# Halves of the unnormed activations for both layer-embedding gates, and a reordered mixer, routing and tail, in a two-layer Hawk / short-conv hybrid

## The chip, the cores and the metric

The kernel runs on one core of a Trainium2 chip. The metric is device time in microseconds, the median of several runs of one program. TensorE multiplies, VectorE and ScalarE do elementwise work, GpSimd a few small things, and SyncE issues most of the transfers from memory. Each engine works its own queue in order; engines wait for one another on semaphores.

## The reference

One inference step of two layers for 264 tokens (256 of a prompt, 8 samples), model width 1024. Everything is float32.

```python
for i in range(2):
    n = rms_norm(h, norm_mix[i]);  z = n @ w_in[i]            # 1024 x 7168, seven sections
    xa, ya, xb, g_post, g_pre, m_a, m_b = split(z)
    ua = causal_dwconv(xa, width 4) + conv_a_b
    ha = rg_lru(ua, block-diagonal gates of 16 heads)           # sigmoid gates and a scan over tokens
    out_a = (ha * gelu(ya)) @ w_a_out[i]
    ub = causal_dwconv(g_pre * xb, width 3)
    out_b = (g_post * ub) @ w_b_out[i]
    h = h + (sigmoid(m_a) * out_a + sigmoid(m_b) * out_b) @ w_o[i]
    n2 = rms_norm(h, norm_ffn[i])
    h = h + (swiglu(n2), d_ff 3072, if i == 0 else top-2-of-8 experts, d_ff 1536)
    h = h + sigmoid(rms_norm(h, norm_ple[i]) @ w_ple_gate[i]) * (p[i] @ w_ple_proj[i])   # layer embedding
return rms_norm(h, final_norm), the recurrent and convolution states
```

## The kernel before

**Tiling.** Activations lie channel-major: 128 partitions, 8 chunks of channels, 264 tokens. Weights are streamed once, in units of 1 MB (128 x 2048 float32, which is 256 output columns for all 8 chunks of input). SyncE loads a unit into one of four raw slots. ScalarE makes its fp16 high half (`hi`, L986), VectorE the low half (`lo`, L1431), and TensorE multiplies each 128 x 128 block in three fp16 products with halves of the activations (high·high, high·low, low·high): 48 matmuls of 264 columns in a unit (L546 to L548). Unit n adds up in one pair of four accumulators, by the parity of n, so it waits until unit n−2 has been copied out by ScalarE (`evac`, L1030), besides its own two halves. `hi(n + LEAD)` and `lo(n + LEAD)`, LEAD = 3, stand in the queues of ScalarE and VectorE among the work on unit n; their places in the code are what sets the order.

**Stages.** Each layer's mixer has 40 units: seven sections of four (x_lru, gelu branch, and so on), then w_a_out, w_b_out and w_o. Layer 0 goes on with an FFN (24 units of gate and up, 12 of down), a layer embedding (its projection, 32 f32 matmuls at L712, and four gate units), then the mixer of layer 1, routing, eight experts (12 gate/up units of 96 token slots each, with a one-hot matrix that gathers the tokens at L844; six down pieces in f32 at L914; a scatter of the results back to the tokens), the second layer embedding, the final norm, and transposes to the output at L962. The 32 f32 matmuls of the recurrent gates (L690) follow the twelfth unit of a mixer.

**Early matrices.** The first matrix behind a norm doesn't wait for it in the mixers and in the FFN: TensorE multiplies halves of h times the norm's weight (`hx`, made chunk by chunk as h is finished, `hx_high` on ScalarE and `hx_low` on VectorE, L1472; `early_unit`, L567 and L568), the per-token factor rstd is multiplied into the product later (L1657 in the mixer), and the sum of squares (L616 on TensorE) and `norm` (reciprocal at L1530, then the normed x at L1551 and L1544) run meanwhile. In the x_lru loop of a mixer VectorE does for each of the four units: scaling by rstd (L1657), a `lo` (L1658), the convolution's other taps (L1567); ScalarE copies the unit out, and does the convolution's first tap from the scaled result (`first_tap`, L1138). Units from the fifth on use the normed x. The two layer-embedding gates are ordinary matrices: statistics over all of h (L627), normed x, then the matrix; ScalarE takes the tanh straight out of the accumulator, VectorE multiplies with the projection and adds to h (L1836, L1840).

**Start-up.** x and all small rows (gains, taps, states) come in by token, and TensorE turns them (L650, L662), x in two parts with the small rows in between.

**Routing and tail.** An expert has 96 slots. For more tokens than that there is a second pass behind a branch: PE, ACT, DVE and GpSimd read a flag from memory right after routing, ahead of the first gather, and take the branch or not. After the last expert TensorE finishes its down product, scatters it, does the projection, and the last gate waits for the norm.

Of the kernel before, what the change touches and what calls it, by code (L numbers as in the profile page):

```python
# [91 lines left out]
def program(nc, a, o):  # L92

    ctx = ExitStack()
    with ctx:
# [17 lines left out]
        g16 = sb("g16", [P, C, LAYERS + 1])  # L113
# [50 lines left out]
        d_slot += [x[:].rearrange("p c t -> p (c t)")[:, 0:UNIT] for x in (xa, ub)]  # L164
        sq = sa
        hx = ga
# [8 lines left out]
        yrows = w1_flat[:, 0:3 * D].rearrange("p (t n) -> p t n", t=3)  # L175
# [57 lines left out]
        h_out, h_ready, g16_ready = sem("h_out"), sem("h_ready"), sem("g16_ready")  # L233
        hx_hi, hx_lo = sem("hx_hi"), sem("hx_lo")
        xa_scaled, tap_ready, g_scaled, t_ready = sem("xa_scaled"), sem("tap_ready"), sem("g_scaled"), sem("t_ready")
        tile_mm, tile_out = sem("tile_mm"), sem("tile_out")
# [14 lines left out]
        sp_ye, sp_sc, sp_h, sp_pass = sem("sp_ye"), sem("sp_sc"), sem("sp_h"), sem("sp_pass")  # L251
        y_out, old_out = sem("y_out"), sem("old_out")
# [9 lines left out]
        AX_VEC = 2  # L262
# [3 lines left out]
        for l in range(LAYERS):  # L266
# [5 lines left out]
            if l == 1:  # L272
                AX_LGT = at + 1
                AX_LOGITS = AX_LGT + 1
                AX_MASK = AX_LOGITS + 2 + 1
                AX_POS = AX_MASK + 3 + 1
                AX_ROUTED = at = AX_POS + 1
            AX_NORM.append(at + 1)
            AX_PLE.append(AX_NORM[-1] + C)
            at = AX_PLE[-1]  # L280
        AX_NORM.append(at + 1)
        AX_OUT = AX_NORM[-1]

# [4 lines left out]
        def _(sp):  # L288
# [24 lines left out]

            def mixer(l):
# [28 lines left out]
            dn = a["moe_w_dn"][0].rearrange("e (c p) m -> p e c m", p=P)  # L343

            def load_gu(j):
# [7 lines left out]
                elif j == SLOTS + 1:  # L353
                    sp.wait_ge(xn_ready, 4 * 5)
# [5 lines left out]

            def load_dn(i):

                e, g = i // DN_U, i % DN_U
                if i < 2:
                    sp.wait_ge(xm_ready, 8)
                elif i == 2:
                    sp.wait_ge(aux_full, AX_ROUTED)
                elif i < D_SLOTS:
                    sp.wait_ge(fill_full[0], 1)
                else:  # L370
                    sp.wait_ge(dn_mm, i - D_SLOTS + 1)
                sp.dma_start(d_slot[i % D_SLOTS].rearrange("p (c m) -> p c m", c=2),
# [1749 lines left out]
```

## Time and profile before

| | |
|---|---|
| runs | 1192.95 us median of 3 (1192.92 to 1193.67) |
| profiled execution | 1193.82 us, of which 1192.1 us are its span |
| granted TensorE clock, mean | 0.987 of full speed |
| busy | TensorE 97%, VectorE 73%, ScalarE 54%, GpSimd 2% |
| memory | 286.5 MB read, 242 GB/s over the span |
| chain that ended last | TensorE 85%, VectorE 9%, ScalarE 3%, issue 1%, DMA 1% |

Times below are microseconds from the start of the span. In a timeline a row gives start, length, engine, line, operation, result and operand tiles, and a count where equal instructions that follow one another are put together; in brackets stand the idle time before it and the instruction that ended that. Matmuls overlap, so the length of one is longer than the distance to the next.

### The profile page before, as it was taken

To read this page: it belongs to the slowest core of one execution; us is meant where nothing else is said; L and a number is where in the kernel's file an instruction comes from. 1 tells how busy PE (TensorE), PEld (TensorE's weight loads), DVE (VectorE), ACT (ScalarE), POOL (GpSimd) and SP (SyncE) were. 2 spreads that over 40 slices of the span, in tenths; PEclk is the share of its full clock that TensorE was granted. 3 is DMA by queue.
4 is the path that set the end of the run, shared out by engine and by line. 5 is a ranking of instruction groups with operands and counts; after the bars stand their busy time and mean duration, and the time that the engine had idled before them with its cause. 6 is when DMAs were issued, how large, how long until landed. Compare 5 with 4: busy or idle time off the path is not lost.

```text
span 1192.1 us, 27219 instructions
## 1 busy us (share of the span) xinstructions
PE 1153.6 (97%) x11887; PEld 928.4 (78%) x11887; DVE 875.0 (73%) x977; ACT 645.4 (54%) x664; POOL 26.8 (2%) x60
## 2 busy tenths in 40 slices
PE   6999999999999999999999996999999999999998
PEld 4888888888888888788888884877767767777466
DVE  4986896878766668995987766977686676866465
ACT  5665744466454446666564445855556455554242
POOL 4000001000000001000001000000000000000000
PEclk8999999999999999999999998999999999999999
DMA  9565566555665654366576546999999999999501
GB/s 282 171 221 201 176 212 205 189 177 177 211 197 190 207 183 158 121 210 213 163 229 198 179 177 253 381 408 398 375 393 372 390 382 370 407 374 333 185 1 37
DMA packets 171067, 289.30 MB, mean 243 GB/s; under 512 B 5195, under 2 KB 132187, under 8 KB 170954
## 3 DMA queue, kind: packets, MB, share of 16 engines
q1 hardware_dynamic: 169040, 283.20, 67.2%
q0 software_dynamic: 1728, 4.16, 1.1%
q8 instruction: 77, 1.26, 0.4%
q10 hardware_dynamic: 202, 0.51, 0.2%
q14 instruction: 20, 0.16, 0.0%
HBM read 286.53 MB, written 1.52 MB: 242 GB/s over the span
## 4 chain that ended last, share of the span: by engine, by line
PE 85%; DVE 9%; ACT 3%; issue 1%; DMA 1%; ACTq 0%; DVEq 0%
PE acc L546 15%; PE acc L548 14%; PE acc L547 14%; PE aux L914 14%; PE acc L901 5%; PE acc L899 5%; PE acc L900 5%; DVE wl L1431 2%; PE acc L538 2%; PE acc L531 2%; PE acc L532 2%; PE aux L844 1%; PE aux L712 1%; PE aux L690 1%; DVE xb L1551 1%
## 5 line engine op out<-in xcount | busy, mean ns | idle before, releaser
L546 PE MATMUL acc<-xn,wh 128*128 128x264 f16 x1280 | 354.0, 277 | 2.4 <-ACT xa L1030 0.9
L547 PE MATMUL acc<-xn,wh 128*128 128x264 f16 x1280 | 354.1, 277 | 0.0
L548 PE MATMUL acc<-xn,wl 128*128 128x264 f16 x1280 | 354.1, 277 | 0.0
L1431 DVE SCALAR_TENSOR_TENSOR wl<-raw,wh 128x2048 f16<-128x2048 f32 x124 | 283.4, 2289 | 93.4 <-ACT wh L986 93.1
L986 ACT ACTIVATE wh<-raw 128x2048 f16<-128x2048 f32 x124 | 235.6, 1903 | 0.0
L901 PE MATMUL acc<-ga,wl 128*128 128x96 f16 x1536 | 199.5, 206 | 0.6 <-issue 0.6
L900 PE MATMUL acc<-ga,wh 128*128 128x96 f16 x1536 | 199.5, 206 | 0.3 <-issue 0.3
L899 PE MATMUL acc<-ga,wh 128*128 128x96 f16 x1536 | 199.5, 206 | 0.0
L1437 DVE SCALAR_TENSOR_TENSOR wl<-raw,wh 128x2048 f16<-128x2048 f32 x64 | 144.3, 2288 | 58.9 <-ACT wh L995 58.9
L995 ACT ACTIVATE wh<-raw 128x2048 f16<-128x2048 f32 x64 | 122.1, 1911 | 100.8 <-PE acc L901 97.0
L900 PEld LDWEIGHTS acc<-ga,wh 128*128 128x128 f16 x1536 | 150.3, 98 | 7.8 <-issue 7.6
L899 PEld LDWEIGHTS acc<-ga,wh 128*128 128x128 f16 x1536 | 150.3, 98 | 7.1 <-issue 6.8
L901 PEld LDWEIGHTS acc<-ga,wl 128*128 128x128 f16 x1536 | 150.2, 98 | 0.4 <-issue 0.4
L546 PEld LDWEIGHTS acc<-xn,wh 128*128 128x128 f16 x1280 | 125.5, 98 | 22.2 <-issue 2.2
L547 PEld LDWEIGHTS acc<-xn,wh 128*128 128x128 f16 x1280 | 125.5, 98 | 19.2
L548 PEld LDWEIGHTS acc<-xn,wl 128*128 128x128 f16 x1280 | 125.5, 98 | 19.0
L1030 ACT ACTIVATE ot<-acc 128x528 f32<-128x528 f32 x47 | 28.7, 610 | 118.3 <-PE acc L548 91.4
L546 PE MATMUL acc<-ga,wh 128*128 128x264 f16 x240 | 66.3, 276 | 0.7 <-ACT sg L1030 0.7
L547 PE MATMUL acc<-ga,wh 128*128 128x264 f16 x240 | 66.2, 276 | 0.0
L548 PE MATMUL acc<-ga,wl 128*128 128x264 f16 x240 | 66.2, 276 | 0.0
L1437 DVE SCALAR_TENSOR_TENSOR wl<-sa,wh 128x2048 f16<-128x2048 f32 x16 | 36.7, 2292 | 31.1 <-ACT wh L995 31.1
L995 ACT ACTIVATE wh<-sa 128x2048 f16<-128x2048 f32 x16 | 30.6, 1912 | 25.1 <-PE acc L901 25.0
(306 smaller groups left out, 1735.7 us busy)
## 6 DMA issues: line engine op xcount, KB each, us to landing
raw<-in_moe_w_gu SPq DMA_DIRECT2D x64, 1024.0 KB, 10.4
raw<-in_w_in SPq DMA_DIRECT2D x56, 1024.0 KB, 5.1
raw<-in_ffn_w_gu SPq DMA_DIRECT2D x24, 1024.0 KB, 5.2
sa<-in_moe_w_gu SPq DMA_DIRECT2D x16, 1024.0 KB, 9.5
xb<-in_moe_w_gu SPq DMA_DIRECT2D x16, 1024.0 KB, 11.0
raw<-in_ffn_w_dn SPq DMA_DIRECT2D x12, 1024.0 KB, 5.1
ya<-in_moe_w_dn SPq DMA_DIRECT2D x10, 1024.0 KB, 7.6
sg<-in_moe_w_dn SPq DMA_DIRECT2D x10, 1024.0 KB, 7.3
```

The costliest lines, as they stand in the source:

```text
L546: nc.tensor.matmul(bank, hi, x[:, 0, x0 + k, :], start=(k == 0), stop=False)
L547: nc.tensor.matmul(bank, hi, x[:, 1, x0 + k, :], start=False, stop=False)
L548: last = nc.tensor.matmul(bank, lo, x[:, 0, x0 + k, :], start=False, stop=(k == k_chunks - 1))
L899: nc.tensor.matmul(bank, hi, x[:, 0, k, :], start=first, stop=False)
L900: nc.tensor.matmul(bank, hi, x[:, 1, k, :], start=False, stop=False)
L901: last = nc.tensor.matmul(bank, lo, x[:, 0, k, :], start=False, stop=end)
L914: last = nc.tensor.matmul(aux[0:CAP, 2 + half, :], hid_e[:, 2 * g + k, :], w[:, k, half * 512:(half + 1) * 512], start=(2 * g + k == 0), s ...
L986: nc.scalar.activation(wh[:, s, 0:size], raw_slot[s][:, 0:size], ACT.Copy, scale=WS).then_inc(hi_done, 1)
L995: nc.scalar.activation(wh[:, j % SLOTS, :], g_slot[j % G_SLOTS], ACT.Copy, scale=WS).then_inc(g_hi, 1)
L1030: nc.scalar.activation(dst, psum_ready(n), func, scale=scale).then_inc(evac_done, 1)
L1431: op(V.scalar_tensor_tensor(out=wl[:, s, 0:size], in0=raw_slot[s][:, 0:size], scalar=WS, in1=wh[:, s, 0:size], op0=ALU.mult, op1=ALU.subtr ...
L1437: op(V.scalar_tensor_tensor(out=wl[:, j % SLOTS, :], in0=g_slot[j % G_SLOTS], scalar=WS, in1=wh[:, j % SLOTS, :], op0=ALU.mult, op1=ALU.su ...
```

## The change

The halves `hx` get two buffers, used in turn, so that one early matrix can be prepared while another runs. Both layer-embedding gates become early matrices, with column `COL_PLE` of gains: VectorE multiplies the product by rstd and 0.5 straight out of the accumulator, ScalarE then takes the tanh (`gate`). The projection moves ahead of the statistics, three chunks of the last one into the last expert's end. The statistics become one matmul (`early_stats`), put into the second unit of an early matrix.

At the start only the mixing gains are turned first, x goes through in one run, and the small rows are turned within unit 1. In the mixers and in the FFN a second `lo` stands ahead of `norm`, and the loops behind it run `lo` one unit further ahead. The branch for overfull experts moves from routing to behind the final norm's statistics on TensorE, ScalarE and VectorE, where the spilled case computes the second layer embedding again (left out below). Two loads of down weights move from behind the first gather into mixer 1. The last expert's down product goes in column halves, with the scatter of the first half and part of the projection in between; its last piece of weights has a place of its own; the output rows move to the raw slots.

```diff
-        hx = ga
+        hx = [ga, gb]
...
+                if i < 2:
+                    sp.wait_ge(xm_ready, 8)
+                elif i == 2:
+                    sp.wait_ge(aux_full, AX_ROUTED)
+                elif i < D_SLOTS:
+                    sp.wait_ge(st_ready, LAYERS)
+                elif i == DN_ALL - 1:
+                    sp.wait_ge(g_lo, GU_ALL)
+                else:
+                    sp.wait_ge(dn_mm, i - D_SLOTS + 1)
+                sp.dma_start(down_slot(i).rearrange("p (c m) -> p c m", c=2),
+                             down_w[:, e, 2 * g:2 * g + 2, :]).then_inc(last_loaded if i == DN_ALL - 1 else d_loaded[i % D_SLOTS], 16)
...
                             load(n + SEC * first + u, src.rearrange("p c s m -> p c (s m)"), u, C, s, SEC)
                 matrix(a["w_a_out"][l], N_MIX[l] + 28)
+                if l:
+                    load_dn(3)
                 matrix(a["w_b_out"][l], N_MIX[l] + 32)
+                if l:
+                    load_dn(4)
                 matrix(a["w_o"][l], N_MIX[l] + 36)
...
+                        if between and (m, k) == (0, C // 2 - 1):
+                            between()
                     if last_unit and m == 0:
                         last.then_inc(tile_mm, 1)
-                    if between and m == 0:
-                        between()
...
-            def early_matrix(n, turn, stats):
-
-                early_unit(n, turn, early_stats if stats == 0 else None)
+            def early_matrix(n, turn, between=None, before_norm=False):
+
+                early_unit(n, turn)
                 for u in range(1, SEC):
-                    unit(n + u, u, u % 2, hx, C, 256, between=early_stats if stats == u else None)
+                    unit(n + u, u, u % 2, hx[turn % 2], C, 256, between=between if u == 1 else None,
+                         last_unit=before_norm and u == SEC - 1)
...
-                nc.tensor.matmul(bank[:, 0:T], ones[:], sq[:, 0, :], start=True, stop=True).then_inc(aux_full, 1)
+                nc.tensor.matmul(bank[:, 0:T], ones[:], rtmp[:], start=True, stop=True).then_inc(aux_full, 1)
+
+            def first_stats():
+
+                small_rows()
+                early_stats()
...
             def mixer(l):
                 n0 = N_MIX[l]
-                early_matrix(n0, 2 * l, 0 if l else 1)
+                early_matrix(n0, HX_MIX[l], early_stats if l else first_stats)
                 if l == 0:
                     embeddings()
-                pe.wait_ge(xn_ready, 4 * (3 * l + 1))
+                pe.wait_ge(xn_ready, 4 * (2 * l + 1))
...
+            def ple(l, n, done=0):
+
+                projected(l, range(done, C))
+                early_stats()
+                if l:
+                    pe.wait_ge(sc_done, C)
+                early_matrix(n, HX_PLE[l], before_norm=True)
 
...
+            for g in range(2):
+                scatter(NE - 2, (4 * g, 4 * g + 1))
+                down_half(0, (g,))
+                scatter(NE - 2, (4 * g + 2, 4 * g + 3))
+            down_half(0, range(2, DN_U))
+            k = FILL["t", NE - 1, 0]
+            pe.wait_ge(fill_done[k % 2], k // 2 + 1)
+            pe.wait_ge(hid_e_ready, NE * BLOCKS)
+            down_half(1, range(2))
+            scatter_last(range(4))
+            down_half(1, range(2, DN_U))
+            for i in range(2):
+                pe.wait_ge(fill_done[i], (len(FILL) + 1 - i) // 2)
+            pe.wait_ge(ys_ready, 2 * NE - 1)
+            projected(1, range(3))
+            scatter_last(range(4, C))
+            ple(1, N_PLE[1], 3)
+
             spilled = pe.value_load(flag[0:1, 0:1], min_val=0, max_val=1)
-            pe.wait_ge(aux_done, AX_ROUTED)
+            norm_stats(0)
...
                     else:
                         hi(n0 + u + LEAD)
-                    if u == 1 - l:
+                    if u == 1:
+                        if l == 0:
+                            small_rows()
                         stats()
                     if u > 0 or l:
                         evac(n0 + u, xa[:, 2 * u:2 * u + 2, 3:3 + T])
-                    if u == 1 - l:
+                    if u == 1:
                         norm_hi()
+                        act.wait_ge(aux_done, AX_VEC)
                     if u:
                         first_tap(u - 1)
...
+            def gate(n, i=None):
+
+                act.wait_ge(*((tile_out, tiles[0]) if i == 0 else (evac_done, n + 1)))
+                x = ot[:, ots[0] % 2] if i is None else ot[:, ots[0] % 2, i]
+                nc.scalar.activation(x, x, ACT.Tanh).then_inc(gate_out, 1)
+                if i != 0:
+                    ots[0] += 1
+
...
                 for u in range(SEC):
                     if n + u + LEAD < N_END:
                         hi(n + u + LEAD)
                     if l == 0 and u:
-                        early_pair(u - 1, 1, False)
-                    if l == 0 and u == SEC - 1:
-                        early_last(n + u, 1, False, ACT.Tanh, 0.5 * UNSCALE)
-                    else:
-                        evac_ot(n + u, ACT.Tanh, 0.5 * UNSCALE, last_unit=u == SEC - 1)
+                        early_pair(u - 1, HX_MIX[1], 1, False)
+                    if u < SEC - 1:
+                        gate(n + u)
+                        continue
+                    tiles[0] += 1
+                    for i in range(2):
+                        gate(n + u, i)
+                        if l == 0:
+                            added(False)
+                            hx_high(C - 2 + i, HX_MIX[1], 1)
+                if l == 0:
+                    square_pair(SEC - 1)
...
                 if l == 0:
                     lo(2)
+                lo(n0 + LEAD)
+                lo(n0 + LEAD + 1)
+                if l == 0:
                     lambdas()
-                lo(n0 + LEAD)
                 norm(v("norm_mix", l))
...
                     s = slice(2 * u, 2 * u + 2)
                     evacuated(n + u)
                     op(V.tensor_tensor(xa[:, s, 3:3 + T], xa[:, s, 3:3 + T], by_rstd(), ALU.mult), xa_scaled)
-                    lo(n + u + 1 + LEAD)
+                    lo(n + u + 2 + LEAD)
                     vec_e.wait_ge(tap_ready, SEC * l + u + 1)
                     conv(ua, xa, 4, row, bias, u)
                 conv_samples(ua, xa, 4, row, bias, ua_ready)
...
                     s = slice(2 * u, 2 * u + 2)
-                    if u < SEC - 1:
-                        lo(n + u + 1 + LEAD)
+                    if u < SEC - 2:
+                        lo(n + u + 2 + LEAD)
                     evacuated(n + u)
...
                 for u in range(SEC):
                     s = slice(2 * u, 2 * u + 2)
-                    if n + u + LEAD < N_END:
+                    x = ot[:, ots[0] % 2]
+                    bank = 2 * ((n + u) % 2)
+                    if u < SEC - 1:
+                        vec_e.wait_ge(unit_mm, n + u + 1)
+                        op(V.scalar_tensor_tensor(out=x, in0=acc[:, bank:bank + 2, 0:T], scalar=0.5 * UNSCALE,
+                                                  in1=by_rstd(), op0=ALU.mult, op1=ALU.mult), evac_done)
+                        if n + u + LEAD < N_END:
+                            lo(n + u + LEAD)
+                        if l == 0 and u:
+                            early_pair(u - 1, HX_MIX[1], 1)
+                        gates_seen[0] += 1
+                        vec_e.wait_ge(gate_out, gates_seen[0])
+                        op(V.scalar_tensor_tensor(out=ya[:, s, :], in0=x, scalar=1.0, in1=ya[:, s, :], op0=ALU.add,
+                                                  op1=ALU.mult), ot_free)
+                        ots[0] += 1
...
             mixer(0)
             lo(N_GU + LEAD)
+            lo(N_GU + LEAD + 1)
             norm(v("norm_ffn", 0))
             for u in range(SEC):
-                if u < SEC - 1:
-                    lo(N_GU + u + 1 + LEAD)
                 evacuated(N_GU + u)
                 x = (pair_u if u % 2 else pair_g)[:, u // 2]
                 op(V.tensor_tensor(x, x, by_rstd(), ALU.mult), dv if u % 2 else g_scaled)
+                if u < SEC - 2:
+                    lo(N_GU + u + 2 + LEAD)
                 if u >= 2:
...
+            for half in range(2):
+                if half:
+                    expert_out(NE - 1, 1)
+                for c in range(4 * half, 4 * half + 4):
+                    vec_e.wait_ge(sc_full, c + 1)
+                    op(V.scalar_tensor_tensor(out=h[:, c, :], in0=acc[:, c % 4, 0:T], scalar=1.0 / XS, in1=h[:, c, :],
+                                              op0=ALU.mult, op1=ALU.add), sc_done)
+                for i in range(2 * half, 2 * half + 2):
+                    early_pair(i, HX_PLE[1], COL_PLE + 1)
             ple(1, N_PLE[1])
-            norm(v("final_norm"), split=False)
+            norm(v("final_norm"), split=False, src=h_end)
+
+            vec_e.wait_ge(aux_done, AX_NORM[6])
```

## Rows read from the trace of the kernel before

**Rows 1.** Page, part 1, by engine: busy us, share of span, instructions.
```profile
PE 1153.6 (97%) x11887; PEld 928.4 (78%) x11887; DVE 875.0 (73%) x977; ACT 645.4 (54%) x664; POOL 26.8 (2%) x60
```

**Rows 2.** Windows: stretch, us, busy us by engine, PEclk, DMA share, GB/s.
```profile
529.83:710.62 180.79, 180.79 (x1579) 157.07 (x1577) 139.29 (x142) 97.06 (x91) 5.60 (x8) 1.00 0.62 203
...
sum 688.79, PE 688.79 PEld 552.30 DVE 504.48 ACT 371.26 POOL 9.35; mean PE 229.60 PEld 184.10 DVE 168.16 ACT 123.75 POOL 3.12
...
48.00:51.50 3.50, 3.40 (x17) 2.43 (x18) 3.43 (x5) 1.47 (x3) 0.00 (x0) 0.54 0.95 299
```

**Rows 3.** Chain that ended last, in time order: start us, us, what.
```profile
95.05 7.12 PE aux L690 x32
...
551.59 7.12 PE aux L690 x32
...
1119.88 3.43 PE aux L914 x8
...
1147.46 7.12 PE aux L712 x32
...
1179.71 1.81 DVE rstd L1530
...
1184.71 3.51 PE aux L962 x16
```

**Rows 4.** VectorE timeline, mixer 1's x_lru loop: start us, us, instruction, idle.
```profile
506.40 0.71 DVE L1657 TENSOR_TENSOR xa<-xa,rstd 128x528 f32<-128x528 f32 x1
...
507.03 2.29 DVE L1431 SCALAR_TENSOR_TENSOR wl<-raw,wh 128x2048 f16<-128x2048 f32 x1
...
509.23 2.71 DVE L1567 SCALAR_TENSOR_TENSOR w<-xa,vec,w 128x256 f32<-128x256 f32 x6
```

**Rows 5.** ScalarE timeline of the same stretch.
```profile
507.15 1.09 ACT L1138 ACTIVATE w<-xa,vec 128x256 f32<-128x256 f32 x2 [1.96 <-DVE xa L1657]
...
508.15 1.89 ACT L986 ACTIVATE wh<-raw 128x2048 f16<-128x2048 f32 x1
```

**Rows 6.** TensorE timeline, mixer 0: two units on normed x.
```profile
48.10 0.27 PE L546 MATMUL acc<-xn,wh 128*128 128x264 f16 x1 [0.92 <-ACT xa L1030]
...
73.28 0.27 PE L546 MATMUL acc<-xn,wh 128*128 128x264 f16 x1 [0.88 <-DVE wl L1431]
```

**Rows 7.** Timelines of TensorE and VectorE, start-up.
```profile
14.54 1.90 PE L662 MATMUL aux<-ident,w 125*128 125x125 f32 x8 [4.08 <-DMA w<-in_state_conv_b]
...
19.19 2.29 DVE L1431 SCALAR_TENSOR_TENSOR wl<-raw,wh 128x2048 f16<-128x2048 f32 x1 [0.32 <-ACT wh L986]
...
21.39 3.32 DVE L1472 SCALAR_TENSOR_TENSOR ga<-h,g,ga 128x264 f16<-128x264 f32 x8
...
21.74 0.38 PE L567 MATMUL acc<-ga,wh 128*128 128x264 f16 x1 [3.37 <-ACT ga L1077]
```

**Rows 8.** Timelines, TensorE and VectorE: layer embedding 0 to mixer 1's norm.
```profile
451.28 2.29 PE L627 MATMUL aux<-sa,ones 128*128 128x264 f32 x8
...
488.48 1.08 PE L616 MATMUL aux<-sa,ones 128*128 128x264 f32 x2 [2.14 <-DVE sa L1483]
...
491.14 1.80 DVE L1530 RECIPROCAL rstd<-std 128x264 f32<-128x264 f32 x1
...
500.83 0.70 DVE L1657 TENSOR_TENSOR xa<-xa,rstd 128x528 f32<-128x528 f32 x1
```

**Rows 9.** ScalarE timeline, mixer 0: the embeddings' copies.
```profile
56.61 1.21 ACT L1129 ACTIVATE pt<-aux 128x264 f32<-128x264 f32 x4
```

**Rows 10.** TensorE timeline, first units of the FFN.
```profile
259.57 0.68 PE L616 MATMUL aux<-sa,ones 128*128 128x264 f32 x2 [1.28 <-DVE sa L1483]
...
273.07 0.29 PE L546 MATMUL acc<-ga,wh 128*128 128x264 f16 x1 [0.67 <-ACT sg L1030]
```

**Rows 11.** Timelines of TensorE and VectorE, routing.
```profile
736.96 0.74 PE L844 MATMUL aux<-ga,w 128*128 128x96 f16 x7 [6.39 <-issue]
...
731.61 1.17 DVE L1963 TENSOR_SCALAR ga<-iota,pos 128x96 f16<-128x96 f32 x6 [2.49 <-ACT w L1298]
```

More of the change, by code:

```diff
@@ L384, in _ @@
                 load_gu(j)
-            for i in range(2, D_SLOTS):
-                load_dn(i)
+            load_dn(2)
             for j in range(10, 20):
@@ L669, in embeddings @@
                     for c in range(PC):
-                        columns(aux_bank(), prows[:, l], c).then_inc(aux_full, 1)
+                        bank = aux_bank()
+                        for t in range(3):
+                            last = nc.tensor.transpose(bank[:, t * P:(t + 1) * P], prows[:, l, t, c * P:(c + 1) * P],
+                                                       ident[:])
+                        last.then_inc(aux_full, 1)
             pe.wait_ge(const_ready, N_FIRST)
-            keep_warm(8)
+            keep_warm(6)
+            first_gains()
+            keep_warm(6)
             pe.wait_ge(x_loaded, 48)
@@ L919, in down, with down_half, scatter_last @@
                 last.then_inc(dn_mm, 1)
+            def down_half(half, pieces):
+                for g in pieces:
+                    i = (NE - 1) * DN_U + g
+                    if half == 0:
+                        if g == DN_U - 1:
+                            pe.wait_ge(last_loaded, 16)
+                        else:
+                            pe.wait_ge(d_loaded[i % D_SLOTS], 16 * (i // D_SLOTS + 1))
+                        pe.wait_ge(hid_e_ready, BLOCKS * (NE - 1) + g // 2 + 1)
+                        if g == 0:
+                            pe.wait_ge(ys_ready, 2 * (NE - 1))
+                    w = down_slot(i).rearrange("p (c m) -> p c m", c=2)
+                    for k in range(2):
+                        last = nc.tensor.matmul(aux[0:CAP, 2 + half, :], hid_e[:, 2 * g + k, :],
+                                                w[:, k, half * 512:(half + 1) * 512], start=(2 * g + k == 0),
+                                                stop=(2 * g + k == EC - 1))
+                    if half:
+                        last.then_inc(dn_mm, 1)
+                    elif g == DN_U - 1:
+                        last.then_inc(y_half, 1)
+            def scatter_last(chunks):
+                for c in chunks:
+                    if c >= 4:
+                        pe.wait_ge(sc_done, c - 3)
+                    scatter_into(acc[:, c % 4, :], NE - 1, c).then_inc(sc_full, 1)
             for g in range(4):
@@ L923, in _ @@
             by_token(0)
-            for e in range(-1, NE):
+            for e in range(-1, NE - 1):
                 for g in range(DN_U):
@@ L1395, in _ @@
                     for half in range(2):
+                        if half and e == NE - 1:
+                            tail_pairs(range(2))
                         if half:
@@ L1404, in _ @@
+            with act.Else():
+                act.nop()
             for g in range(2):
@@ L1501, in last_to_early, with last_to_h @@
                     add(c, ot[:, ots[0] % 2, i], ot_free if i else h_ready, h_ready)
-                    hx_low(c, column)
+                    hx_low(c, turn, column)
                 ots[0] += 1
                 fold(SEC - 1)
-            def last_to_h(n, add):
+            def last_to_h(n, add, src=h):
                 for i, c in enumerate((C - 2, C - 1)):
@@ L1523, in _, with token_scale @@
             norms = [0]
-            def norm(gain, split=True, scaled=None):
+            full = [0]
+            def token_scale():
                 k = norms[0]
@@ L1537, in norm @@
                 settle()
+            def norm(gain, split=True, scaled=None, src=h):
+                token_scale()
+                k = full[0]
+                full[0] += 1
                 if scaled is not None:
@@ L1550, in norm @@
                     for c in (2 * i, 2 * i + 1):
[L1551 removed]
+                        op(V.scalar_tensor_tensor(out=nf[:, c, :], in0=src[:, c, :], scalar=col(gain, c), in1=rstd[:],
                                                   op0=ALU.mult, op1=ALU.mult), dv if c % 2 == 0 else nf_ready)
@@ L1784, in mixer @@
                     late = n + u + LEAD >= N_MOE
-                    if not late:
+                    if not late and (l or u < SEC - 1):
                         lo(n + u + LEAD)
```

573 lines of the change are left out of this document (329 added, 244 removed).

## The prediction

> **What bounds the kernel now.** I read the busy shares first, then TensorE's stretches, then the waits that end each gap. TensorE is busy for 97% of the span [rows 1]. In three long stretches, together 688.8 us, it never pauses (the sum row has TensorE busy for all of them): from 73.28 to 251.28, the ninth weight unit of layer 0's mixer to that mixer's end; the same in layer 1; and 780 to 1110 of the expert stage [rows 2]. What is done there by VectorE, ScalarE or DMA is covered; the change leaves TensorE's work there as it is, so these stretches move as blocks. The change can gain or lose only at the joints between them: start-up and the first units of mixer 0, norm before the FFN, layer embedding 0 with the first units of mixer 1, routing, and the tail. Within a joint the question is which queue releases TensorE last.
>
> The measure at a mixer is the start of its gate matmuls (32 f32 matmuls): 95.05 and 551.59 us [rows 3]. They follow twelve units. A unit of 48 matmuls takes 5.4 us: the stretch from 529.83 to 710.62 is 32 units, the 7.12 us of gates and eight short transposes, (180.8 − 7.1) / 32 [rows 2, 3].
>
> **The change part by part.**
>
> **1. The second low half ahead of the norm (both mixers).** This is the largest term, and a loss. In the loop over the four x_lru units VectorE scales unit u by rstd, makes a low half (`lo`), then runs the convolution [rows 4]; before, it was the low half of unit u+4, whose high half ScalarE had long made. So a turn takes 5.57 us (506.40 to the convolution's end, 509.23 + 2.71 = 511.94, and the handover to the next scaling). After, it is `lo` of unit u+5. ScalarE's queue makes that high half only after `first_tap(u)`, and the tap waits for the scaling of unit u [rows 5]. The turn becomes a ring over two engines: scaling 0.71, tap 1.04 until the conversion starts behind it, conversion 1.89, `lo` 2.20, convolution 2.74, handovers 0.04: 8.62 us. In the old order tap and conversion (2.9 us) ran beside `lo` and convolution. The convolution is queued behind the waiting `lo`, the next scaling behind that, and TensorE waits for all of it, since unit u+4 needs an accumulator that ScalarE empties behind the same conversion; already before, the first such unit, at 48.10, waited for exactly that [rows 6]. Three turns lie between the first and the fourth scaling: 3 × 3.05 = 9.15 us per mixer. Its bounds are 0 (another order hides it) and 12.2 (four turns); three is what the unit numbers give.
>
> After such gaps TensorE starts at half clock: at 48.10, after an idle 0.92 us and short transposes, the granted clock averaged 0.54 over 3.5 us, all but 1.2 GHz, which is some 1.6 us of work lost [rows 2, 6]. Where units are spaced by the ring that is hidden, except in the last: 1.5 us per mixer (bounds 0, if the rest is hidden too, and 3, if it comes twice).
> The Trainium skill, "TensorE: Matmul & The Clock Gate", section "HAM oscillation — how this bites in real kernels", says that matmul bursts alternating with waits start cold each time; the window from 48 us agrees for one gap. Taken to the letter, for three gaps per mixer instead of one, it would add 2 × 2 × 1.6 = 6.4 us to the sum, near rival E.
>
> **2. Start-up.** Before, the transposes of x stop for the small rows' DMA (4.08 us idle), ScalarE copies these rows, then converts unit 0; VectorE's first `lo` is at 19.19 and TensorE's first unit at 21.74 [rows 7]. After, only the mixing gains are turned ahead, x goes through in one run, and the small rows are turned within unit 1. VectorE's copies of h then end about 13.9; the first `lo` needs the weights, whose landing the trace doesn't show: 13.9 if they are there, 16 if not; I take 14.8, a little behind the copies. From `lo` 0 to the end of the first scaling VectorE is a solid queue: 2.2 + eight low halves of h 3.3 + `lo` 2.2 + folds 2.65 + three `lo` 6.6 (before two) + 0.2 + from reciprocal to scaling's end 10.4 [rows 8] = 27.5. That makes 42.3 instead of 44.4. The 5.5 us of earlier start are thus half eaten by the added `lo` alone. Mixer 0: −2.1, + 9.15, + 1.1 for ScalarE's four embedding copies, which now stand in the ring's third turn [rows 9], + 1.5 clock, − 0.9 for the old wait on VectorE ahead of unit 8 that is gone [rows 6], and about −0.5 for handovers: **+8.3**, gates at about 103.3. Bounds +5 and +11.
>
> **3. FFN norm.** Two waits of TensorE go: 1.28 us for the sum of squares, which moves into unit 1, and 0.67 for an accumulator; one of the two matmuls of 0.68 goes too, 0.34 [rows 10]. With VectorE's list in the new order (xn ready near 273, third accumulator empty near 274.4, TensorE there at 276.2) nothing replaces them: **−2.3**, bounds −2.4 and 0.
>
> **4. Layer embedding 0 and the first units of mixer 1.** The projection (7.12 us) now covers the new early halves of h, and the norm statistics ahead of it, eight matmuls of 2.13 us to the projection, become one, some 0.4 [rows 8, 10]: TensorE ends the gate matrix 1.7 us earlier, at 480.5. But rstd is now multiplied in by VectorE (0.71 us for two column blocks, 0.43 for one, taken from the rstd scaling in rows 4), between matmul and tanh, on the path that makes the next h. VectorE's list per gate unit: product 0.71, `lo` 2.2, early pair 0.83 to 1.55 (low halves at 3.32 / 8 [rows 7], fold taken as 0.71), two updates of the size of the scaling 1.42: 5.2 to 5.9 against 5.4 for a unit, so it ends behind. Then two single columns in series (product, tanh, two updates, handover to ScalarE and back): the last low half of h comes at about 489.2, statistics at 492.6 against 488.48 [rows 8]. TensorE's early start is lost here; its first unit ends near 490.5 instead of 492.2. VectorE then owes three `lo` before the norm (before one in this place): reciprocal at 496.9 against 491.14, **+5.8** [rows 8]. Slack before was 2.2 us at the eighth unit (scaling at 500.83 and three turns of 5.57, against the unit's true start). Mixer 1: 5.8 + 9.15 − 2.2 + 1.5 = **+14.3**, gates at 565.9 before shifts ahead of it. Bounds +11 (half clock hidden, chain 1.8 shorter) and +17.
>
> **5. Branch moved from routing to the tail.** Now TensorE idles 6.39 us until 736.96, put down to issue; VectorE, with the same branch, began its first one-hot at 731.61 after 2.49 us behind ScalarE's copies [rows 11]. Without the branch the one-hot can end at 730.7 and the gather start at 731.0, and keeps the full clock (it ran at half after the idle time): gate-up starts near 733.6 instead of 741.3, **−7.7**. Two loads of the down weights go ahead into mixer 1, where DMA is 0.62 busy [rows 2]. Bounds −5 (weights arrive no earlier) and −8.
> The Trainium skill, "Advanced Engine Details and Errata", section "Control Flow Timing", gives some 108 ns for a compare-and-branch; by that figure this gain would be 0.1 us. The 6.39 us row differs, and I go by the row.
>
> **6. Tail.** Column halves let half the scatter and the h halves run beside the second half of the last down product (a piece of both halves is 3.43 us [rows 3]); the norm statistics no longer wait for all of h, and eight idle matmuls go. My schedule has the gate matrix start at 1146.7; before, it starts behind the projection, 1147.46 + 7.12 = 1154.6 [rows 3]: −7.8. The product with rstd adds 0.6 at the end. The old final reciprocal, 1179.71 [rows 3], becomes 1172.6. The branch now stands after the last statistics; at up to 6.4 us [rows 11] it ends at 1177 to 1178, with VectorE's norm, which took 5.0 us to the first transpose at 1184.71 [rows 3]. So **−6.8**, bounds −8 and −3.
>
> **Sum.** 8.3 − 2.3 + 14.3 − 7.7 − 6.8 = **+5.8 us**. The profiled execution is 1193.82 us (span 1192.1 and 1.7 around it), 0.87 above the median 1192.95 of the runs: 1199.6 for such a one, **1198.7** at the median.
>
> **Rivals.**
> A. The ring of part 1 doesn't bind and all waits go: mixer 0 gains 11 us, mixer 1 1.7, the rest stands: 1192.95 − 11 − 1.7 − 2.3 − 7.7 − 6.8 = 1163.5. For it speaks that VectorE and ScalarE each have time over; against it the wait at 48.10 and that both queues run in order. It decides if a turn stays under 5.4 us.
> B. The ring binds, but losses and gains are each at their kinder end: mixers +5 and +11, others −2.4, −8, −8: 1190.5; about even.
> C. The branch costs its 6.4 us in the tail unhidden and weights limit the experts: −5 and −3 in parts 5 and 6: 1205.2.
> D. Only a branch's small cost is saved in routing: 1198.7 + 7.6 = 1206.3. The skill's figure in part 5 would give that.
> E. The mixers lose more (half clock in more units, late first weights): +11 and +17: 1204.1.
>
> **How the numbers follow.** Forecast, 1195.3 to 1202: 0.57; C, D and E, 1202 to 1210: 0.16; near cancellation by B, within 0.2% (2.4 us, about what a measurement tells from no change): 0.15; B and more, 1182 to 1190.5: 0.04; A: 0.08. So faster 0.12, same 0.15, slower 0.73. The range 1191 to 1206 leaves out A, the far half of B, and the upper end of C to E.
>
> **What would show it.** In the changed kernel: the x_lru loop's scalings 8.6 us apart (5.57 would refute part 1), ScalarE's conversion right before each `lo` there; gates at 103 and about 20 us later than now minus the FFN's gain in mixer 1 (between 566 and 575); no idle time over 1 us ahead of the first gather; the last gate matrix some 8 us sooner after the last gate-up. I am wrong if a scaling doesn't wait for the tap, if weights land late at start, or if the branch's cost grows at the end.

## The result and the profile after

The changed kernel takes 1206.19 us (median of four runs, 1202.27 to 1208.76). Against the kernel before its time is 1.0106 times as long (95% interval 1.0072 to 1.0141): slower by about 12.7 us, where +5.8 was forecast. By that ratio it is 1205.6 us, at the upper end of the range (1191 to 1206) and not near the 1198.7 us. One more run of the kernel before took 1819.89 us; it is left out of every number here, and no run shows why it was slow.

The page of the changed kernel, part 1: TensorE's busy time fell by 3.8 us against [rows 1], its span grew by 12.7 (1192.1 to 1204.8).

```profile
PE 1149.8 (95%) x11871; PEld 924.5 (77%) x11871; DVE 872.8 (72%) x975; ACT 651.6 (54%) x681; POOL 26.7 (2%) x60
```

As before [rows 2], TensorE doesn't pause in the long stretches. The sum of three windows of the changed kernel, 110.30 to 203.82, 577.36 to 735 and 800 to 1120 (us in all, then busy us by engine):

```profile
sum 571.16, PE 571.16 PEld 451.07 DVE 420.69 ACT 313.18 POOL 6.31; mean PE 190.39 PEld 150.36 DVE 140.23 ACT 104.39 POOL 2.10
```

So the difference lies at the joints. The chain of the changed kernel, in order of time (start us, us, what); L728 are the gate matmuls, L1833 the scalings by rstd, L1697 the reciprocals, L845 a gather of the second expert's stage:

```profile
2.50 17.91 DMA raw<-in_w_in
...
66.79 0.72 DVE xa L1833
...
76.52 0.72 DVE xa L1833
...
110.30 7.12 PE aux L728 x32
...
509.82 1.73 DVE rstd L1697
...
577.36 7.12 PE aux L728 x32
...
809.11 1.02 PE aux L845 x24
...
1190.62 0.73 PE aux L657 x2
...
1192.25 1.81 DVE rstd L1697
```

The row of the kernel before that answers to the gather, and from the changed kernel's timeline the projection, which follows the FFN's last matmul:

```profile
790.68 1.02 PE aux L844 x24
```

```profile
464.18 7.28 PE L749 MATMUL aux<-pt,side 128*128 128x264 f32 x32
```

Each measure below is the shift against the kernel before up to that point; what a joint adds is its shift less that of the row above.

| joint | measure | forecast | measured |
|---|---|---|---|
| start-up and mixer 0 | gates, 95.05 to 110.30 | +8.3 | +15.25 |
| FFN norm | end of the FFN's matmuls, 451.28 [rows 8] to 464.18 in the timeline: 12.90 | −2.3 | −2.35 |
| layer embedding 0 and mixer 1 | gates, 551.59 to 577.36: 25.77 | +14.3 | +12.87 |
| routing | gather, 790.68 to 809.11: 18.43 | −7.7 | −7.34 |
| tail | span, 1192.1 to 1204.8: 12.7 | −6.8 | −5.73 |
| sum | | +5.8 | +12.7 |

Four of five joints came within 1.5 us; the start alone is 7.0 us off. The ring of part 1 stands in the trace. VectorE and ScalarE of the changed kernel in mixer 0's x_lru loop (start us, us, instruction, idle time before it and what ended it; L1595 is the low half, L1740 the convolution, L1091 the conversion, L1248 the first tap):

```profile
49.50 0.70 DVE L1833 TENSOR_TENSOR xa<-xa,rstd 128x528 f32<-128x528 f32 x1
...
53.23 2.29 DVE L1595 SCALAR_TENSOR_TENSOR wl<-raw,wh 128x2048 f16<-128x2048 f32 x1 [3.02 <-ACT wh L1091]
...
55.44 2.71 DVE L1740 SCALAR_TENSOR_TENSOR w<-xa,vec,w 128x256 f32<-128x256 f32 x6
...
58.18 0.71 DVE L1833 TENSOR_TENSOR xa<-xa,rstd 128x528 f32<-128x528 f32 x1
```

```profile
50.30 1.09 ACT L1248 ACTIVATE w<-xa,vec 128x256 f32<-128x256 f32 x2 [2.01 <-DVE xa L1833]
...
51.30 1.89 ACT L1091 ACTIVATE wh<-raw 128x2048 f16<-128x2048 f32 x1
```

Scaling at 49.50, tap at 50.30, conversion right behind it at 51.30, low half at 53.23 after 3.02 us idle, convolution, next scaling at 58.18. Turns are 8.68 and 8.61 us (49.50 to 58.18, and on to 66.79 in the chain; 8.62 was forecast, 5.57 before); the third takes 9.73, with the embeddings' four copies (+1.1) in it. TensorE waits for it before the units on normed x; the last row here is routing, where 6.39 us [rows 11] became 0.38:

```profile
24.77 0.38 PE L593 MATMUL acc<-ga,wh 128*128 128x264 f16 x1 [10.29 <-issue]
...
53.94 0.38 PE L571 MATMUL acc<-xn,wh 128*128 128x264 f16 x1 [2.36 <-ACT xa L1135]
...
62.54 0.27 PE L571 MATMUL acc<-xn,wh 128*128 128x264 f16 x1 [1.53 <-ACT xa L1135]
...
72.78 0.38 PE L571 MATMUL acc<-xn,wh 128*128 128x264 f16 x1 [4.68 <-ACT ya L1135]
...
756.75 0.94 PE L845 MATMUL aux<-ga,w 128*128 128x96 f16 x18 [0.38 <-ACT w L1433]
```

What the forecast missed stands in the first of these rows and at the chain's start: unit 0's weights took 17.91 us from their issue and landed at 20.41, so the first matmul came at 24.77, not sooner than 21.74 [rows 7] but 3 us later. VectorE had copied h by 12.07 and then waited 10.30 us for the first conversion:

```profile
22.37 2.29 DVE L1595 SCALAR_TENSOR_TENSOR wl<-raw,wh 128x2048 f16<-128x2048 f32 x1 [10.30 <-ACT wh L1091]
```

### The profile page after: what moved, and what is told of

Same layout as the page of the kernel before. It is cut to its first block, busy times and chain, and to the rows that moved or that the text cites. A ratio compares the mean times of both kernels' runs of the same rounds, so it can differ in the third digit from the quotient of the medians.

```text
span 1204.8 us, 27207 instructions
## 1 busy us (share of the span) xinstructions
PE 1149.8 (95%) x11871; PEld 924.5 (77%) x11871; DVE 872.8 (72%) x975; ACT 651.6 (54%) x681; POOL 26.7 (2%) x60
## 4 chain that ended last, share of the span: by engine, by line
PE 85%; DVE 8%; ACT 4%; issue 1%; DMA 1%; ACTq 0%; SPq 0%; DVEq 0%
PE acc L571 14%; PE acc L573 14%; PE acc L572 14%; PE aux L915 12%; PE acc L901 5%; PE acc L900 5%; PE acc L902 5%; DVE wl L1595 2%; PE aux L936 2%; DMA raw<-in_w_in 1%; ACT wh L1091 1%; PE acc L556 1%; PE acc L563 1%; PE acc L557 1%; PE aux L845 1%
## 5 line engine op out<-in xcount | busy, mean ns | idle before, releaser
L1595 DVE SCALAR_TENSOR_TENSOR wl<-raw,wh 128x2048 f16<-128x2048 f32 x124 | 282.9, 2289 | 117.8 <-ACT wh L1091 117.5
L571 PE MATMUL acc<-xn,wh 128*128 128x264 f16 x1184 | 330.1, 279 | 20.6 <-ACT ya L1135 11.9
L572 PE MATMUL acc<-xn,wh 128*128 128x264 f16 x1184 | 330.2, 279 | 0.0
L573 PE MATMUL acc<-xn,wl 128*128 128x264 f16 x1184 | 330.0, 279 | 0.0
L1091 ACT ACTIVATE wh<-raw 128x2048 f16<-128x2048 f32 x124 | 235.5, 1902 | 9.0 <-DMA raw<-in_w_in 9.0
L571 PEld LDWEIGHTS acc<-xn,wh 128*128 128x128 f16 x1184 | 117.1, 99 | 41.3 <-issue 13.2
L573 PEld LDWEIGHTS acc<-xn,wl 128*128 128x128 f16 x1184 | 117.0, 99 | 18.6
L572 PEld LDWEIGHTS acc<-xn,wh 128*128 128x128 f16 x1184 | 117.0, 99 | 18.6
L1135 ACT ACTIVATE ot<-acc 128x528 f32<-128x528 f32 x41 | 24.9, 608 | 105.9 <-PE acc L573 79.2
L571 PE MATMUL acc<-gb,wh 128*128 128x264 f16 x192 | 53.3, 278 | 0.0
```

The source lines that it names most:

```text
L571: nc.tensor.matmul(bank, hi, x[:, 0, x0 + k, :], start=(k == 0), stop=False)
L572: nc.tensor.matmul(bank, hi, x[:, 1, x0 + k, :], start=False, stop=False)
L573: last = nc.tensor.matmul(bank, lo, x[:, 0, x0 + k, :], start=False, stop=(k == k_chunks - 1))
L1091: nc.scalar.activation(wh[:, s, 0:size], raw_slot[s][:, 0:size], ACT.Copy, scale=WS).then_inc(hi_done, 1)
L1135: nc.scalar.activation(dst, psum_ready(n), func, scale=scale).then_inc(evac_done, 1)
L1595: op(V.scalar_tensor_tensor(out=wl[:, s, 0:size], in0=raw_slot[s][:, 0:size], scalar=WS, in1=wh[:, s, 0:size], op0=ALU.mult, op1=ALU.subtr ...
```

## The experiments

Each run edits one of the two kernels and is compared with the kernel before, run beside it on the same chip (median there 1193.7 to 1195.3). The number behind each time is its ratio to the kernel before, with the 95% interval in brackets. The theory: the ring costs some 9 us per mixer, and late weights the rest.

**e1: conversion ahead of the first tap.** It leaves VectorE's list as it is and changes only ScalarE's order.

```diff
-                    if u:
-                        first_tap(u - 1)
+                    if u >= 2:
+                        first_tap(u - 2)
...
                     hi(n + u + LEAD)
+                    if u < 2:
+                        first_tap(SEC - 2 + u)
...
-                    if u == 0:
-                        first_tap(SEC - 1)
```

> The changed kernel with one edit: in the x_lru loop ScalarE makes the conversion of the next weight unit ahead of the first tap, not behind it. VectorE's list, with its second low half ahead of the norm, stays. Theory (a ring of scaling, tap, conversion, low half and convolution sets a turn of 8.6 us): the turn falls to about 5.6 us, the gates of mixer 0 start near 97 instead of 110.3, mixer 1 takes some 12 us less, together about 1181 us. Rival (the turn is long because VectorE owes a low half more, whatever ScalarE's order): turns stay above 8 us, time within 3 us of 1206.

Measured: 1180.71 us, ratio 0.9874 (0.9858 to 0.9891). VectorE, then ScalarE, in the same loop:

```profile
49.08 0.71 DVE L1833 TENSOR_TENSOR xa<-xa,rstd 128x528 f32<-128x528 f32 x1
...
49.69 2.29 DVE L1595 SCALAR_TENSOR_TENSOR wl<-raw,wh 128x2048 f16<-128x2048 f32 x1
...
54.64 0.71 DVE L1833 TENSOR_TENSOR xa<-xa,rstd 128x528 f32<-128x528 f32 x1
```

```profile
50.05 1.08 ACT L1248 ACTIVATE w<-xa,vec 128x256 f32<-128x256 f32 x2
...
51.04 1.90 ACT L1091 ACTIVATE wh<-raw 128x2048 f16<-128x2048 f32 x1
```

The low half starts right behind the scaling, the tap runs beside it, and a turn is 5.56 us (49.08 to 54.64). The gates, from the chain:

```profile
96.01 7.12 PE aux L728 x32
...
552.08 7.12 PE aux L728 x32
```

Mixer 0 came back by 14.3 us (110.30 to 96.01), the way from gates to gates by 11.0 (467.06 to 456.07). The ring is shown, and it was of the order on ScalarE, not of VectorE's amount of work, which is the same here.

**e2: one low half ahead of the norm, as before the change.**

```diff
                 lo(n0 + LEAD)
-                lo(n0 + LEAD + 1)
...
-                    lo(n + u + 2 + LEAD)
+                    lo(n + u + 1 + LEAD)
...
```

> The changed kernel with the mixers' low halves as before the change: one ahead of the norm, and the loops one unit less ahead. All else of the change stays. Theory: turns of 5.57 us as before, the gates of mixer 0 near 98.3 (only the later start of 3.2 us stays), mixer 1 +1.4 us against before instead of +12.9, together about 1183 us. Rival (the loss comes from the early gate of layer embedding 0 and from late weights): not more than 5 us come back, 1201 or above.

Measured: 1184.64 us, 0.9907 (0.9891 to 0.9924). Two scalings, and mixer 0's gates:

```profile
46.83 0.70 DVE L1832 TENSOR_TENSOR xa<-xa,rstd 128x528 f32<-128x528 f32 x1
...
52.40 0.71 DVE L1832 TENSOR_TENSOR xa<-xa,rstd 128x528 f32<-128x528 f32 x1
```

```profile
98.15 7.12 PE aux L728 x32
```

Turns are 5.57 us, the gates at 98.15. Mixer 1, from gates to gates and with the FFN's 2.35 us set apart, takes 3.0 us more than before, where 1.4 was expected. So the second low half, in the order in which it was put, cost the loss; in e1's order it does no harm: 3.9 us less than here by the medians, with intervals that just meet. From the first scaling to mixer 0's gates it is 60.80 us in the changed kernel (49.50 to 110.30), 51.32 here (46.83 to 98.15) and 46.93 in e1 (49.08 to 96.01). So the ring cost 9.5 us of this way, and the second low half gains 4.4 on it once the ring is gone, for the 2.25 us by which it delays the first scaling.

**e3: units 1 to 3 issued only when unit 0 has landed.**

```diff
                     sp.wait_ge(lo_done, n - LEAD)
+                elif n:
+                    sp.wait_ge(w_loaded[0], 16)
```

> The changed kernel with one edit: the loads of weight units 1 to 3 are issued only when unit 0 has landed. Theory (the first four units share the transfer engines, so unit 0 lands late, at 20.4 us): unit 0 lands near 14 to 15, TensorE's first unit starts 5 to 6 us sooner, about 1200 us, and the runs of the kernel, which spread over 6.5 us, lie closer together. Rival (the small transfers of the other queues or the latency itself hold unit 0 back): it lands at 19 or later and the time stays within 2 us of 1206.

Measured: 1208.52 us, 1.01 (1.0083 to 1.0118). Two of ScalarE's conversions that waited for a landing, of units 0 and 4:

```profile
19.04 1.91 ACT L1093 ACTIVATE wh<-raw 128x2048 f16<-128x2048 f32 x1 [7.04 <-DMA raw<-in_w_in]
...
34.58 1.91 ACT L1093 ACTIVATE wh<-raw 128x2048 f16<-128x2048 f32 x1 [0.75 <-DMA raw<-in_w_in]
```

A miss. Unit 0 landed at 19.0, 16.5 us behind its issue, although no other unit was on the way, and unit 4's conversion, at 34.58, became late in its turn. Sharing among the first units isn't what holds unit 0 back.

**e5: GpSimd's first small transfers held until unit 0 has landed** (embeddings' rows, router, gate blocks, old states).

```diff
+            pool.wait_ge(w_loaded[0], 16)
             for l in range(LAYERS):
                 pool.dma_start(prows[:, l, 0, :], ...)
```

> The changed kernel with one edit: GpSimd issues its first small transfers (the embeddings' rows, the router, the gate blocks, two copies of states) only when weight unit 0 has landed. Theory (after the run with units 1 to 3 held back, which landed unit 0 at 19.0 us all the same: the many small transfers of the other queues hold it back): unit 0 lands near 13 to 14 us instead of 17 to 20, TensorE's first unit starts 4 us or more sooner, and the time falls by about as much, to some 1203 us beside a before of 1195. Rival (the transfer itself takes that long from its issue): it lands at 16.5 or later, within 2 us of the changed kernel.

Measured: 1204.1 us, 1.0088 (1.0071 to 1.0105), not to be told from the changed kernel's 1.0106. The issue of unit 0 in the transfers' view (size, us to landing), first of the kernel before, then of the changed one, then of e5:

```profile
raw<-in_w_in SPq DMA_DIRECT2D x1, 1024.0 KB, 14.7
```

```profile
raw<-in_w_in SPq DMA_DIRECT2D x1, 1024.0 KB, 17.9
```

```profile
raw<-in_w_in SPq DMA_DIRECT2D x1, 1024.0 KB, 11.4
```

ScalarE's conversions of units 3 and 4 in e5:

```profile
29.06 1.91 ACT L1092 ACTIVATE wh<-raw 128x2048 f16<-128x2048 f32 x1 [2.91 <-DMA raw<-in_w_in]
...
32.48 1.91 ACT L1092 ACTIVATE wh<-raw 128x2048 f16<-128x2048 f32 x1 [1.51 <-DMA raw<-in_w_in]
```

Unit 0 lands 6.5 us sooner than in the changed kernel, and sooner than in any run with that start (14.2 us at the least), so the small transfers did hold it back. But now they meet units 3 and 4, which land at 29.0 and 32.5. VectorE's reciprocal moves from 39.82 to 36.80 only, and the gates from 110.30 to 108.74.

**e6: e1 and e5 together.**

> The changed kernel with ScalarE's conversion ahead of the first tap, as in the run that did that alone, and GpSimd's first small transfers held back until weight unit 0 has landed. Theory: the two gains add up, some 4 us below that run's 1180.7. Rival: the start is not bound by the landing, the same time as that run within 1 us.

Measured: 1178.71 us, 0.9878 (0.9861 to 0.9896). Its profile has mixer 0's gates at 93.25, 2.8 us ahead of e1's, but by the ratios it can't be told from e1 (0.9874). Inconclusive on the time.

**e9: e1, and the small transfers held until unit 4 has landed.** As e5's edit with 32 in place of 16, which is the slot's second landing.

> As the run with both edits (conversion ahead of the first tap, GpSimd's small transfers held until unit 0 has landed: 1178.7 us), but they are held until weight unit 4 has landed. In that run units 3 and 4 landed late instead, at 28.8 and 32.3 us. Theory (the small transfers push back whatever weights are on the way, and they must not meet the first five units): these units land sooner, the conversion of unit 4 starts before 28 us, and the kernel gains another 3 to 4 us, to some 1175. Rival (VectorE's list, not the landing, then sets the start of mixer 0): within 1.5 us of 1178.7.

Measured: 1174.51 us, 0.9829 (0.9812 to 0.9846), the best of all versions and clear of e1. Unit 0's issue, VectorE's reciprocal, and mixer 0's gates:

```profile
raw<-in_w_in SPq DMA_DIRECT2D x1, 1024.0 KB, 11.0
```

```profile
32.51 1.80 DVE L1698 RECIPROCAL rstd<-std 128x264 f32<-128x264 f32 x1
```

```profile
89.14 7.12 PE aux L729 x32
```

The gates of mixer 0 start 6.9 us ahead of e1's. Unit 4's conversion starts by 27.3. VectorE's first `lo` starts at 15.45 and its reciprocal at 32.51; the prediction's queue had them at 14.8 and, 42.3 less 10.4, at 31.9. With the weights out of the way VectorE's list sets the start as it was worked out.

**e4: the branch put back at routing in the changed kernel**, with its old body on TensorE, ScalarE and VectorE, and none behind the final norm.

> The changed kernel with the branch for overfull experts back at routing on TensorE, ScalarE and VectorE, with its old body, and none behind the final norm (the second computation of the layer embedding for a spilled case falls away with it, which this input doesn't take). Theory (the branch cost the idle 6.4 us at routing and costs nothing where it was moved to): an idle time of some 6 us ahead of the first gather comes back, about 1213 us. Rival (the gain at routing came from the two loads that go ahead into mixer 1, and a branch is worth 0.1 us): within 1 us of 1206.

Measured: 1208.39 us, 1.0106 (1.0089 to 1.0122): no difference from the changed kernel by the ratios, a miss for the theory. ScalarE's write of the flag, VectorE's first one-hot and TensorE's first gather:

```profile
753.93 0.14 ACT L1420 ACTIVATE flag<-aux 1x1 int32<-1x1 f32 x1
```

```profile
755.68 1.17 DVE L2128 TENSOR_SCALAR ga<-iota,pos 128x96 f16<-128x96 f32 x6 [2.40 <-ACT w L1408]
```

```profile
756.36 1.20 PE L888 MATMUL aux<-ga,w 128*128 128x96 f16 x24 [1.57 <-DVE ga L2128]
```

VectorE again idles 2.40 us, as in [rows 11] (2.49). Its one-hot starts 1.75 us behind the write of the flag, and 0.25 us behind it in the changed kernel, which has no branch there (755.65 to 755.90): the branch costs VectorE 1.5 us. TensorE starts as soon as the first half of that one-hot is there, after 1.57 us: its own branch adds nothing that can be seen. From gates to gather it is 180.61 us (575.75 to 756.36), against 179.39 in the changed kernel and 185.37 in the kernel before: 1.2 us for the branches, not 6. The rival, that the gain came from the two loads, isn't decided by this time; e7 speaks against it.

**e7 and e8: TensorE's branch in the kernel before,** taken out in e7 (the other engines keep theirs), and in e8 moved along in TensorE's instructions by twelve more short matmuls ahead of it. In this input no expert is overfull, and the branch jumps over its body.

```diff
-            keep_warm(6)
+            keep_warm(18)
             pe.wait_ge(aux_done, AX_POS)
             spilled = pe.value_load(flag[0:1, 0:1], min_val=0, max_val=1)
```

> The kernel before, with TensorE's branch at routing taken out (the other engines keep theirs, so a spilled case would not be computed; this input has none). Theory (TensorE's idle 6.39 us ahead of the first gather is this branch): the gather starts behind VectorE's one-hot, some 4 us sooner and at full clock, 5 to 6 us faster than the kernel before, ratio near 0.995. Rival (with the branch put back into the changed kernel the idle time was only 1.57 us, so it isn't the branch's own price): within 1 us of the kernel before.

> The kernel before, with twelve more short matmuls ahead of TensorE's branch at routing, which move its place in TensorE's instructions and take some 1.4 us. Theory (the idle time belongs to the branch as such): it stays near 6.4 us, the kernel is 0 to 1.5 us slower. Rival (it depends on where the branch's target lies among the instructions): the idle time is another, between 1 and 6 us, and the kernel up to 3 us faster.

Measured: e7 1188.71 us, 0.996 (0.9948 to 0.9971); e8 1192.35 us, 0.999 (0.998 to 0.9999). In e7 the write of the flag and the first gather, then in e8 the write, the short matmuls and the first gather:

```profile
729.31 0.14 ACT L1268 ACTIVATE flag<-aux 1x1 int32<-1x1 f32 x1
```

```profile
731.83 0.37 PE L802 MATMUL aux<-ga,w 128*128 128x96 f16 x5 [1.24 <-DVE ga L1921]
```

```profile
728.94 0.14 ACT L1310 ACTIVATE flag<-aux 1x1 int32<-1x1 f32 x1
```

```profile
728.74 4.09 PE L605 MATMUL acc<-identh 128*128 128x512 f16 x18
```

```profile
734.87 0.81 PE L844 MATMUL aux<-ga,w 128*128 128x96 f16 x15 [2.03 <-issue]
```

The write of the flag in the kernel before:

```profile
729.86 0.14 ACT L1310 ACTIVATE flag<-aux 1x1 int32<-1x1 f32 x1
```

So in the kernel before TensorE's branch did cost about 4.8 us (0.4% of 1193; 3.5 to 6.2 by the interval). The idle time behind it is 2.03 us in e8 instead of 6.39, but most of that is filling: the twelve matmuls took 2.6 us (18 in 4.09, six in 1.48 before), not the 1.4 expected, and ran while the branch was under way. A better measure is the way from the write of the flag to the gather: 7.10 us before (729.86 to 736.96), 5.93 in e8, 2.52 in e7 without TensorE's branch, 2.43 in e4. Against e7 the branch adds 4.6 us in its old place, 3.4 in e8, and in e4, with the same body in the changed kernel, nothing behind VectorE's. The 1.2 us between the kernel before and e8 come from one profile each, though the times agree with them (0.1%).

## Why the prediction was right or wrong, point by point

**Part 1, the ring: right, to 0.1 us a turn.** e1 and e2 take it away in two ways and get the time back. Rival A (no ring, 1163.5 us) is refuted. Half clock behind the gaps was there too: 0.56 of full speed from 54 us and 0.50 from 72.7, behind waits of 2.36 and 4.68 us (windows of the changed kernel):

```profile
54.00:57.50 3.50, 3.50 (x19) 2.48 (x20) 3.43 (x6) 0.00 (x0) 0.00 (x0) 0.56 0.12 30
...
72.70:76.30 3.60, 3.52 (x17) 2.39 (x18) 3.53 (x7) 0.00 (x0) 0.00 (x0) 0.50 0.30 73
```

The second is the lower of the clock's two levels, 1.2 GHz, and the first is close to it. This agrees with the Trainium skill, "TensorE: Matmul & The Clock Gate", section "HAM oscillation — how this bites in real kernels", for these two gaps. It doesn't for the third: behind the gap at 62.54 (1.53 us idle) the unit took 5.56 us at a granted 1.00. The prediction's 1.5 us per mixer for a late unit wasn't measured by itself.

**Part 2, start-up: the step that failed.** The term "the first `lo` at 14.8" was mis-sized: it was 22.37. The prediction let it begin at 13.9 to 16 and said that the trace of before doesn't show when the weights land. The transfers' view of it does: issued at 2.49, unit 0 took 14.7 us there and landed at 17.2, just when ScalarE came to it behind the small rows:

```profile
17.24 1.91 ACT L986 ACTIVATE wh<-raw 128x2048 f16<-128x2048 f32 x1
```

So no wait was seen, and the weights were taken to be there earlier. By these rows alone the first `lo` could not come before some 19.1 us (17.2 and a conversion of 1.91; an estimate), 4.3 us past the term; the other 3.2 us are the longer landing, 17.9 for 14.7. (The 5.5 us of earlier start that the prediction names don't follow from its rows: 19.19 less 14.8 is 4.4, and its sum goes by 4.4.) The 7.6 us of that term are the whole miss: the first scaling ended at 50.20 instead of 42.3 (27.8 us behind the first `lo`, 27.5 forecast), the gates came 7.0 us later than forecast, and the bound of +11 was passed. e9 shows the term as it was meant: with the small transfers out of the way the first `lo` stands at 15.45 and the first scaling ends at 42.89. Rival E named late first weights, but priced them into both mixers; mixer 1 stayed inside its bounds. That its +28 for both mixers is what was measured (15.25 and 12.87) is luck. And the time is still at the end of the range, with this bound overrun, only because the other four joints came within 1.5 us of their terms.

Why unit 0 took 14.2 to 17.9 us in executions with the same start (14.2 in e4, 17.0 in e1, 16.9 in e2), and 14.7 to 15.1 in three of the kernel before and its variants, stays open. That these landings also make the changed kernel's runs spread over 6.5 us was not tried by itself.

**Part 3, FFN: right** (−2.35), both waits are gone from the list of TensorE's waits.

**Part 4, layer embedding 0 and mixer 1: right, 1.4 us too dear.** The reciprocal came at 509.82; from the FFN's end that is 45.64 us, against 39.86 before (491.14 − 451.28): +5.8, as forecast.

**Part 5, routing: right sum, half the reason.** The gather's wait went (−6.0), and full clock behind it gave the rest: −7.34. The granted clock is the third figure from the end of a window's row, here 0.58 in the kernel before and 1.00 in the changed one, each from the first gather on:

```profile
736.96:742.00 5.04, 5.04 (x71) 5.04 (x72) 0.38 (x2) 2.29 (x6) 0.00 (x0) 0.58 1.01 395
```

```profile
756.75:762.00 5.25, 5.17 (x113) 4.97 (x114) 4.79 (x5) 2.50 (x7) 0.00 (x0) 1.00 1.03 411
```

That a branch costs 6.39 us as such is wrong. e7 shows 4.8 us for TensorE's branch in its old place; VectorE's costs 1.5 us; and in e4 all of them together cost 1.2 us. Rival D would have given the measured time, by a mechanism that isn't there.
**Part 6, tail: right, 1.1 us too hopeful.** The gate matrix started 7.4 us sooner than the shift of 18.43 (1165.41 in the timeline, 1154.42 before; 7.8 forecast). The product with rstd in two columns in series cost 1.6 at the end, not 0.6: the last statistics at 1190.62 follow the matrix's last matmul by 3.45 us, by 1.88 before. Behind them nothing was added: from the reciprocal to the first transpose it is 5.0 us as before, so the moved branch is hidden, and rival C falls.

## What to carry to other kernels

Hoisting one more step ahead of a wait shifts which step stands in the loop behind it: look up where the other engine makes what that step reads, and put that ahead too (e1 turns +12.7 us into −15). Where a start is to come sooner, ask of everything it needs when it arrives, from the transfers' own times and not from waits, since an arrival that is just in time shows none. A stall behind a branch is measured at one place in the instructions and doesn't hold for another.

## What the runs showed of the hardware

In this kernel, small transfers issued by GpSimd delayed a large one on SyncE's queue: from its issue to its landing 1 MB took 14.2 to 17.9 us with them (eight profiles), 11.0 to 11.4 us without (e5, e6, e9). They delay whatever is on the way, unit 0 or units 3 and 4, so holding them back helped clearly only when they met none of the first five units (e9). And the same branch over the same body added 4.6 us on TensorE in one place (the kernel before against e7) and nothing behind VectorE's in another (e4).
